# Feed-forward stage: where ScalarE makes the high parts of the next weight units

**Profiler page.** The page is one execution under the profiler, slowest core; times in us unless marked ns, Lnnn a source line. Parts: engine busy times, 40 slices in busy tenths (PEclk is TensorE's granted clock), DMA queues, the critical chain, the costliest instruction groups (busy, mean ns, idle before and its releaser), DMA issues.

```text
span 2257.2 us, 33325 instructions
## 1 busy us (share of the span) xinstructions
PE 2190.1 (97%) x10984; PEld 1763.5 (78%) x10984; DVE 1126.6 (50%) x1534; ACT 907.1 (40%) x1589; POOL 1071.7 (47%) x787
## 2 busy tenths in 40 slices
PE   8999999999999999999999999999999988999996
PEld 6788888888888887777788788887788766778885
DVE  7842234444442263555426722338576457888513
ACT  4243344344343443444333344344545443333322
POOL 5654444544544444444345644435323333555553
PEclk9999999999999999999999999999999999999998
DMA  4233222323323322111132333323210022323332
GB/s 138 93 103 101 94 93 93 102 93 98 97 93 102 99 93 94 57 58 64 40 102 84 93 102 94 102 87 110 76 58 2 1 75 66 97 90 100 95 111 93
DMA packets 53646, 194.32 MB, mean 86 GB/s; under 512 B 6080, under 2 KB 6336, under 8 KB 53568
## 3 DMA queue, kind: packets, MB, share of 16 engines
q1 hardware_dynamic: 52560, 191.13, 26.5%
q10 hardware_dynamic: 1008, 2.14, 0.3%
HBM read 191.14 MB, written 2.10 MB: 86 GB/s over the span
## 4 chain that ended last, share of the span: by engine, by line
PE 48%; issue 31%; POOL 18%; DVE 2%; ACT 1%; POOLq 1%; ACTq 0%; DVEq 0%
POOL w_lo L596 17%; PE proj L667 11%; PE proj L668 11%; PE proj L669 11%; PE aux L801 2%; PE proj L826 2%; PE proj L755 1%; PE proj L757 1%; PE proj L756 1%; PE aux L804 1%; PE aux L812 1%; PE proj L924 1%; PE aux L924 1%; PE proj L1054 0%; DVE cy L2010 0%
## 5 line engine op out<-in xcount | busy, mean ns | idle before, releaser
L596 POOL TENSOR_TENSOR w_lo<-w_stage,w_hi 128x512 fp32r<-128x512 f32 x716 | 993.1, 1396 | 1019.7 <-ACT w_hi L1291 1019.1
L1291 ACT ACTIVATE w_hi<-w_stage 128x512 fp32r<-128x512 f32 x716 | 437.8, 627 | 773.5 <-PE proj L669 700.9
L667 PE MATMUL proj<-xh,w_hi 128*128 128x512 f32 x1696 | 670.1, 395 | 13.6 <-POOL w_lo L596 13.6
L668 PE MATMUL proj<-xl,w_hi 128*128 128x512 f32 x1696 | 661.1, 390 | 0.0
L669 PE MATMUL proj<-xh,w_lo 128*128 128x512 f32 x1696 | 660.9, 390 | 0.0
L667 PEld LDWEIGHTS proj<-xh,w_hi 128*128 128x128 f32 x1696 | 318.6, 188 | 97.2 <-POOL w_lo L596 27.2
L669 PEld LDWEIGHTS proj<-xh,w_lo 128*128 128x128 f32 x1696 | 318.8, 188 | 66.9
L668 PEld LDWEIGHTS proj<-xl,w_hi 128*128 128x128 f32 x1696 | 318.9, 188 | 66.8 <-issue 2.4
L667 PE MATMUL proj<-act_h,w_hi 128*128 128x512 f32 (+1 forms) x840 | 327.1, 389 | 0.6 <-POOL w_lo L596 0.6
L669 PE MATMUL proj<-act_h,w_lo 128*128 128x512 f32 (+1 forms) x840 | 326.8, 389 | 0.0
L668 PE MATMUL proj<-act_l,w_hi 128*128 128x512 f32 (+1 forms) x840 | 326.8, 389 | 0.0
(11 more groups left out here) (331 smaller groups left out, 2323.5 us busy)
## 6 DMA issues: line engine op xcount, KB each, us to landing
w_stage<-stream SPq DMA_DIRECT2D x358, 512.0 KB, 3.5
out<-x_res SPq DMA_DIRECT2D x4, 512.0 KB, 2.6
x_res<-x SPq DMA_DIRECT2D x2, 512.0 KB, 8.2
consts_sb<-consts ACTq DMA_DIRECT2D x1, 640.0 KB, 3.9
x_res<-x ACTq DMA_DIRECT2D x1, 512.0 KB, 7.3
x_res<-x SPq DMA_DIRECT2D x1, 256.0 KB, 3.4
x_res<-x ACTq DMA_DIRECT2D x1, 256.0 KB, 5.1
pos_i<-pos ACTq DMA_DIRECT2D x1, 256.0 KB, 2.6
```

What stands on the lines that cost most here:

```text
L596: pool.tensor_tensor(w_lo[:, at, :], w_stage[:, at, :], w_hi[:, at, :].bitcast(F32), ALU.subtract).then_inc(stage_free, 1)
L667: pe.matmul(o, w_hi[:, slot, cols], hi, start=(b == 0), stop=False)
L668: pe.matmul(o, w_hi[:, slot, cols], lo, start=False, stop=False)
L1291: act.activation(w_hi[:, u % RING, :], w_stage[:, u % RING, :], ACT.Copy).then_inc(hi_done, 1)
```

**Old kernel.**

- time, median of 3: 2263.84 us (2263.08 to 2264.74)
- profiled execution, its own time: 2259.54 us
- its span: 2257.2 us
- TensorE busy in the span: 2190.1 us (97%)
- VectorE, ScalarE, GpSimd busy: 1126.6, 907.1, 1071.7 us
- low parts on GpSimd, 716 of 128x512: 993.1 us, 1396 ns each
- high parts on ScalarE, 716 of 128x512: 437.8 us, 627 ns each

**Reference program.**

```python
def conv_glu_ffn(h, w_up, conv_w, conv_b, w_down):
    u = causal_depthwise_conv_2(h @ w_up, conv_w) + conv_b      # 3 taps along the tokens
    gate, up = jnp.split(u, 2, axis=-1)
    return (jax.nn.gelu(gate, approximate=True) * up) @ w_down
...
        h = rms_norm_2(x, ffn_pre_norm[l])
        x = x + rms_norm_2(conv_glu_ffn(h, w_up[l], ffn_conv_w[l], ffn_conv_b[l], w_down[l]), ffn_post_norm[l])
```

**Change tried.** Before, ScalarE makes the next four units (two each in the first two feature tiles) ahead of the gate function of tile f, and none between the gate function and the copy of the product. After, it makes two ahead of the gate function and two between the gate function and the copy. As the first two tiles now make four units each, every later unit is made two (ahead of the gate function) or four (ahead of the copy) sooner in ScalarE's list, and the last tile makes none. The loop is two tiles shorter, and these two stand behind it.

```diff
                 if ph == "ffn":
-                    def gated(f, units=4):
-                        his(units)
+                    def gated(f, ahead_of_gate=2, ahead_of_product=2):
+                        his(ahead_of_gate)
                         tile.up(2)
                         act.wait_ge(gate_done, gates.up())
                         act.activation(yg[:, 0, :], yg[:, 0, :], ACT.Gelu_apprx_tanh).then_inc(silu_done, 1)
                         silus.up()
+                        his(ahead_of_product)
                         operand(f, prod_done, prods.up())
 
-                    gated(0, 2)
-                    gated(1, 2)
-                    with Rolled(act, FT // 2 - 1, {unit: 8, tile: 4, gates: 2, silus: 2, prods: 2}) as i:
+                    gated(0)
+                    gated(1)
+                    with Rolled(act, FT // 2 - 2, {unit: 8, tile: 4, gates: 2, silus: 2, prods: 2}) as i:
                         for t in range(2):
                             gated(i * 2 + (2 + t))
+                    gated(FT - 2)
+                    gated(FT - 1, 0, 0)
                     out_tiles_of_y(6)
```

**Predicted.** The prediction took VectorE's list to bound the feed-forward stage, with the gain capped by stalls at about 12 us. Less overlap with GpSimd, 0.6 us a pair over 11 pairs, gave 6 to 7 us: 2257.5 us, between 2250 and 2264.

**After the run.** Run time stayed within half a per cent, up by 0.32%.

The change makes the kernel slower: 2271.67 us median (7 runs, 2265.79 to 2273.79) against 2263.84 us (7 runs, 2261.04 to 2266.82), a ratio of 1.0032 with a 95% interval of 1.002 to 1.0044, some 7.8 us. The profiled execution took 2273.79 us with a span of 2272.0 us. It enters the feed-forward stage 8 us later than that of before. The code ahead of the stage is the same in both, and among the executions profiled here without short low parts the stage's first eviction lies anywhere from 1880.4 to 1890.2 us, so all that follows is counted from that eviction.

A forecast was written before the change was run, and what follows sets the result against it.

The forecast's parts named there:

- VectorE and not TensorE sets the stage: Feed-forward stage: VectorE's evictions take 22.2 us a pair of feature tiles, never waiting for TensorE, which could take 21.6.
- an earlier TensorE only waits longer for the fifth unit of the down projection: Down projection: its fifth unit still follows the last product's copy, so TensorE, already waiting 0.4 us, waits longer if earlier.
- spread at one per unit: GpSimd's subtractions, no longer in bursts of four, overlap VectorE's three-operand instructions less: 0.6 us a pair, 6 to 7 us.
- the 22.2 us of the prediction: Feed-forward stage before the change: time per pair from VectorE's 44 evictions, which start from 1880.4 to 2119.2 us.
- The way named as the strongest to the other side: Spread subtractions overlap more of VectorE's list than bursts did: 0.5 us a pair, time 2269 us; slower given 0.12.
- all slower outcomes together: Whole kernel: the changed kernel comes out slower, chance 0.12, against faster 0.58 and same 0.30.

**Why the change made the kernel slower, and where the prediction failed.**

The main cause: VectorE's list of instructions sets the pace of the up projection, and the new order on ScalarE made that list 4.6 us longer. GpSimd makes a low part right after ScalarE's high part. With four units in one run behind the copy of the product, the subtractions fell on the three steps of the convolution and, once in two feature tiles, on the low part of the product. With two behind the copy and two behind the gate function, all of them fall on convolution steps, and on more: 73 slowed instructions and not 63. Over the stage the four groups of VectorE that suffer from GpSimd grew from 157.6 to 162.2 us, and the evictions from 238.8 to 243.4 us.

The second part, 2.1 us of the 6.7 that the profiled executions differ by from the first eviction on, is by the traces TensorE itself. It reaches the down projection sooner after the first eviction (230.6 us and not 234.8), uses the four units that are made, and waits 8.1 us for the fifth, which ScalarE makes behind the last copy. In that wait the granted clock falls from 1.00 to 0.50 (of 2.4 GHz, so 1.2 GHz). When TensorE works again a matmul takes 0.43 us at first, and 0.23 from about 2143.7 us on. The Trainium skill, "TensorE: Matmul & The Clock Gate", Part 1, says that an idle TensorE is set back to half its rate; the trace agrees, 1.00 before the wait and 0.50 from 2135 to 2142 us, its last part and the first matmuls after it.

Point by point:

- That VectorE and not TensorE sets the stage was right. VectorE never waits for TensorE before or after the change. With the units made four sooner but in one run, TensorE's waits in the up projection fell from 9.1 to 1.8 us, and the evictions still took 238.2 us, for 238.8 before.
- That an earlier TensorE only waits longer for the fifth unit of the down projection was right: 0.4 us became 8.1. Left out was what such a wait costs beyond itself, the 2.1 us at the lower clock. With the units made four sooner but still four in one run, this is all that is left: TensorE waits 8.3 us, the stage to the end is 1.2 us longer, and the kernel takes 2265.31 us against 2264.48, which is no difference (ratio 0.9991 to 1.0017).
- The step that failed is the estimate that the subtractions, "spread at one per unit", would overlap less of VectorE's list, by 0.6 us a pair of feature tiles and 6 to 7 us in all, which was the whole forecast gain. The list grew by 4.6 us instead. They were not spread at one per unit. Freed slots set ScalarE's time only when TensorE is behind; in the changed kernel ScalarE never waited for a slot or a transfer before a high part in the up projection (0.0 us of idle time, 17.6 before), so the units come two at a time, tied to the copy and the gate function, and these are tied to VectorE. Such bursts overlap more: 22.9 us a pair and not 22.5 (copies of the product two feature tiles apart start at 1944.42 and 1967.36 us after the change, at 1943.40 and 1965.89 before; the 22.2 us of the prediction is the mean over all evictions, of which the first come faster). The way named as the strongest to the other side, 0.5 us a pair and 2269 us, is the one that came; all slower outcomes together had been given a chance of 0.12.
- That the split is the cause, and not the earlier weights, was shown by doing each alone. Two and two without being sooner took 2271.14 us (ratio 1.0028, 1.0018 to 1.0039) with the longer list, 162.1 us; sooner without the split took 2265.31 us with the list of before; the kernel before took 2264.48 beside them.
- That it acts through GpSimd's work was shown by cutting GpSimd's subtractions to 64 of their 512 columns: the four groups fall to 105.7 us with the change and 105.6 without, and from the first eviction to the end the kernel with the change is no longer the slower one (360.1 us and 366.1). So the subtractions cost the kernel before 10.7 us from the first eviction on (376.8 to 366.1), where TensorE's waits for late weights in the up projection were 9.1 us. The medians fall by more, to 2246.66 and 2247.61 us; that is some 17 us below the kernel before (11 to 24 by the interval), but the cut had begun some 70 us ahead of the stage, so part of it was gained there.

ScalarE's waits before high parts from 1878 to 2140 us, before and then after, show the pacing (busy, mean | idle before, releaser):

```profile
L1291 ACT ACTIVATE w_hi<-w_stage 128x512 fp32r<-128x512 f32 x93 | 53.3, 620 | 17.6 <-PE proj L669 12.1 <-DMA w_stage<-stream 4.9
```

```profile
L1291 ACT ACTIVATE w_hi<-w_stage 128x512 fp32r<-128x512 f32 x89 | 50.5, 616 | 0.0
```

Open: the 2.1 us of the clock were read from one trace of each kernel, and the medians do not show them. With the split alone the long wait was gone and the clock stayed at 1.00, and its trace was 3.1 us shorter than that of the change from the first eviction on (380.4 and 383.5 us); but its median, 2271.14 us, is within 0.6 us of the 2271.67 with the change.

**What to carry to other kernels.**

Before feeding the engine that waits, see whether another engine never waits for it: here VectorE's own waits never named TensorE, and earlier weights alone did not help. When work on GpSimd is moved in time, list which of VectorE's instructions it will then run beside, from the order of what triggers it, and do not assume an even spread. A TensorE that arrives early at a fixed wait can lose more than the wait, if its clock falls in it; here that was 2.1 us by the traces.

**What the runs showed of the hardware.**

A 128x512 float32 three-operand instruction of VectorE that reads SBUF has two durations here: 0.75 us alone, and about 1.55 beside a subtraction on GpSimd, which itself goes from 1.29 us to about 1.6 (6.43 for four). The evictions, with one input in PSUM, stay at 0.69 us throughout (at most 0.696). The Trainium skill, "SBUF — State Buffer", section "SBUF: two separate sides", says that a VectorE instruction with two inputs in SBUF and a GpSimd instruction that reads SBUF lock a shared pair of ports against each other: the one that starts first has it for its whole instruction, and the other is blocked. The two levels agree with taking turns. That the other is blocked for the whole instruction does not fit as it stands: 0.75 and 1.29 us one after the other would be 2.04 us, and VectorE's instructions beside a burst start 1.69 us apart (2046.61 and 2048.30). With 64 columns a subtraction still took 0.39 us (mean, in the run with the change), so a part of it seems not to need the ports; that is an inference, which no run tried.
